# Down pieces with two consecutive rows to a partition, and gate and up columns read with a step of four

## The chip, the cores and the metric

One Trainium2 chip, of which the kernel uses one core. The metric is the device time of one execution in microseconds (us). The profile is one execution recorded by the hardware profiler. TensorE is called PE below (PEld is its weight load), VectorE DVE, ScalarE ACT, GpSimd POOL; SP is the engine that issues most DMAs.

## The reference

Two transformer blocks on 256 tokens of width 1024, all in float32. The part that matters here is the mixture of experts at the end of the first block: 32 experts, two for each token, a hidden width (FF) of 512.

```
a = xb @ w_gate[ex]                      # [rows, 1024] @ [1024, 512]
u = xb @ w_up[ex]                        # [rows, 1024] @ [1024, 512]
y = (jax.nn.silu(a) * u) @ w_down[ex]    # [rows, 512] @ [512, 1024]
```

Each y is weighted and added to its token's row. Before it stand attention, convolution and memory branches; after it comes the second block, with a state-space part, a gated delta rule part and a feed-forward part. The second block's context side (256 context tokens) doesn't depend on the first block.

## The kernel before, in words

The whole program is written by hand for each engine, with semaphores. All weights are streamed once from HBM through a ring in SBUF by DMAs that SP issues in one fixed order (`load`, L2940 to L2947). Before each load SP waits until the place that the piece goes to is free (`wait_freed`, L526).

The experts run between about 429 and 938 us of the span. They are interleaved with the context side of the second block by a schedule with hand-written costs (`mixed_schedule`, L160); each engine walks through it in this order. For each expert the weights come in six pieces of 1 MB: gate and up in halves (`ga`, `ua`, `gb`, `ub`; 4 of 8 row blocks each) and down in halves (`da`, `db`). Up to 14 pieces have a place: 8 in the ring, 6 in areas lent by other buffers (L26). A place comes free when PE has passed the piece's last matmul.

How a piece lies in HBM and SBUF (`unit_source`, L445): a gate or up half has, for partition p, rows 8p to 8p+3 or 8p+4 to 8p+7 of 512 numbers, so 8192 consecutive bytes of HBM to a partition. A down half of before has 256 consecutive rows of 1024 numbers; `load` splits them as `(k p)`, so that partition p gets rows p and 128+p, two runs of 4096 bytes.

PE's part for an expert, with up to 32 token rows (`experts_pe`, L1910):

- `wide(e, part)` (L1922): gate and up together. For each of 4 row blocks k and each j of 4, one matmul with a stationary of 32 columns (the tokens) and a moving operand of 2 x 128 columns: columns 128j to 128j+127 of gate and of up. Its result goes to partitions 32j to 32j+31 of one PSUM bank, so the four j use four different column groups of the array. An expert has 32 such matmuls in two halves.
- silu on ACT (L2041), the product on DVE (L2089), `turn(e)`: one 128 x 128 transpose. After it, partition c holds FF feature 128j + c of token r in column 32j + r.
- `down(e)` (L1949): for j in 0 to 3 and for four groups g of 256 output columns, a matmul with stationary `actT_e[:, .., 32j:32j+32]` and moving `w[:, j % 2, 256g:256g+256]`, again in four column groups. w is the view of `da` for j 0 and 1, and of `db` for j 2 and 3.

The profile counts each float32 matmul twice: two weight loads and two matmul instructions. So a half of `wide` stands there as x32. Of `down`, 16 matmuls stand as x32 as well.

```
for j in range(4):
    last = nc.tensor.matmul(wide.dst[CAP * j:CAP * (j + 1), 0:2 * P], hcT[:, q % 2, k, rows],
                            both[:, :, k % 4, j * P:(j + 1) * P], start=k == 0, stop=k == KD - 1)
```

Of the kernel before, what the change touches and what calls it, by code (L numbers as in the profile page):

```python
# [14 lines left out]
P = 128  # L15
D = 1024
KD = D // P
# [11 lines left out]
WIDE = 512  # L29
# [172 lines left out]
def two_block_kernel(nc, a, out):  # L202
# [3 lines left out]
    with ctx:  # L206
# [216 lines left out]
        def wait_drained(eng, key):  # L423
            _, bank, turn = order.at[key]
            eng.wait_ge(drained[bank], turn + 1)
# [19 lines left out]
        def unit_source(name):  # L445

            kind, i = name.rstrip("0123456789"), int(name[len(name.rstrip("0123456789")):] or 0)
            if name.startswith("w2"):
                kind, i = "w2", int(name[2:])
            if kind in ("ga", "gb", "ua", "ub"):  # L450
                half = slice(4 * (kind[1] == "b"), 4 * (kind[1] == "b") + 4)
                return [(a["w_gate" if kind[0] == "g" else "w_up"][0, i].rearrange("(p k) n -> p k n", p=P)[:, half, :], 4)]
            if kind in ("da", "db"):
                first = 256 * (kind == "db")
                return [(a["w_down"][0, i, first:first + 256, :], 2)]
            if kind == "in":
                return [(a["w_in"][0, :, i * WIDE:(i + 1) * WIDE], 8)]
            if kind == "mk":
                return [(a["w_mem_kv"][0, :, i * WIDE:(i + 1) * WIDE], 8)]
            if kind == "pa":  # L460
                return [(a["w_proj_attn"][0], 2)]
            if kind == "pc":
                return [(a["w_proj_conv"][0, 512 * i:min(512 * i + 512, 768), :], 4 if i == 0 else 2)]
            if kind == "pm":
                return [(a["w_proj_mem"][0], 4)]
            if kind == "wo":
                return [(a["w_out"][0, :, i * WIDE:(i + 1) * WIDE], 8)]
            if kind == "ad":
                return [(a["w_ada_2"][0, :, i * WIDE:(i + 1) * WIDE], 8)]
            first = {"xb": 1024, "q": 2592, "k": 3616, "v": 4640, "z": 0, "gt": 5664}  # L470
            if kind in first:
                c = first[kind] + i * WIDE
                return [(a["w_in_2"][0, :, c:c + WIDE], 8)]
            if kind == "cx":
                c = 1024 + i * 256 if i < 5 else 3616 + (i - 5) * 256
                return [(a["w_in_2"][0, :, c:c + 256], 8)]
            if kind == "w2":
                return [(a["w_out_2"][0, 512 * i:512 * i + 512, :], 4)]
            if kind in ("fg", "fu"):
                w = a["w_ffn_gate_2" if kind == "fg" else "w_ffn_up_2"]  # L480
                return [(w[0, :, i * WIDE:min((i + 1) * WIDE, FFN)], 8)]
            assert kind == "fd", name
            return [(a["w_ffn_down_2"][0, 512 * i:min(512 * i + 512, FFN), :], 4 if i < 5 else 2)]
# [5 lines left out]
        def unit_views(name):  # L489

            views, (home, offset) = [], slot_place(unit_slot[name])
            for src, tiles in unit_source(name):
                width = src.shape[-1]
                views.append(home[:, offset:offset + tiles * width].rearrange("p (k n) -> p k n", k=tiles))
                offset += tiles * width
            return views
# [8 lines left out]
        for n, name in enumerate(stream, -len(before_experts)):  # L505
            if name not in mixed_names:
                slots = oldest([(slot, slot + 1) for slot in range(0, SLOTS if name in before_experts else KEPT, 2)])
            else:
                usable = [*range(SLOTS), *(slot for slot in LENT if n < mixed_names.index(LENT[slot][1]))]
                if name[0] == "g":  # L510
                    pair = oldest([pair for pair in PAIRS if pair[0] in usable and pair[1] in usable])
                if name[0] in "gu":
                    slots = pair[0:1] if name[0] == "g" else pair[1:2]
                else:
                    slots = oldest([(slot,) for slot in usable])
            unit_slot[name] = slots[0]
            held_before[name] = [holder[slot] for slot in slots if slot in holder]
            for slot in slots:
                holder[slot], taken_at[slot] = name, n
            arrivals[slots[0]] += 16 * len(unit_source(name))  # L520
            landed_by[name] = arrivals[slots[0]]
            if name == mixed_names[-1]:
                mixed_last = dict(holder)
# [249 lines left out]
        def second_block_pe(pe, open_tile, unit, used, transposes, product, tokens_by_weights, split_product):  # L773
# [136 lines left out]
            def long_product(key, names, lhs, middle=None):  # L910

                banks = [open_tile((key, t, half), FOUR, closes_next=False) for t in range(NT) for half in range(2)]
                tiles = [sum(n for _, n in unit_source(name)) for name in names]

                def piece(n, j, w):
# [994 lines left out]
        def experts_pe(pe, open_tile, unit, used, transposes):  # L1910
# [11 lines left out]
            def wide(e, part):  # L1922
                q, rows = e // 4, slice(CAP * (e % 4), CAP * (e % 4) + CAP)
                if e % 4 == 0 and part == "a":
                    for half in range(2):
                        wait_drained(pe, ("hc", q, half))
                if part == "a":
                    wide.dst = open_tile(("gu", e), THREE, closes_next=False)
                unit(f"g{part}{e}")
                unit(f"u{part}{e}")  # L1930
                both = gate_and_up(part, e)
                for k in range(4) if part == "a" else range(4, KD):
                    for j in range(4):
                        last = nc.tensor.matmul(wide.dst[CAP * j:CAP * (j + 1), 0:2 * P], hcT[:, q % 2, k, rows],  # L1934
                                                both[:, :, k % 4, j * P:(j + 1) * P], start=k == 0, stop=k == KD - 1)
                if part == "a":
                    pieces_passed[0] += 1
                    last.then_inc(passed, 1)
                    unit_freed[f"ga{e}"] = unit_freed[f"ua{e}"] = passed, pieces_passed[0]
                else:  # L1940
                    order.close(("gu", e))
                    last.then_inc(filled, 1)
                    unit_freed[f"gb{e}"] = unit_freed[f"ub{e}"] = filled, order.at[("gu", e)][0] + 1
# [40 lines left out]
            for e in range(EXPERTS):  # L1984
                for part in "ab":
                    wide(e, part)
                    yield f"gate_up_{part} {e}"
                if e:
                    down(e - 1)
                    yield f"down {e - 1}"  # L1990
                turn(e)
                yield f"turn {e}"
                if e % 4 == 1:
                    if e // 4 + 1 < QUADS:
                        gather(e // 4 + 1)
                        yield f"gather {e // 4 + 1}"
                    if e // 4:
                        scatter(e // 4 - 1)
                        yield f"scatter {e // 4 - 1}"
# [4 lines left out]
        def gate_and_up(part, e):  # L2004
            g, u = unit_slot[f"g{part}{e}"], unit_slot[f"u{part}{e}"]
            if u < SLOTS:
                both = ring_flat[:, :].rearrange("p (s n) -> p s n", s=SLOTS)[:, g:u + 1:u - g, :]
            else:
                first, apart = LENT[g][0], LENT[u][0] - LENT[g][0]
                both = area[:, first:first + 2 * apart].rearrange("p (w n) -> p w n", w=2)[:, :, 0:SLOT]  # L2010
            return both.rearrange("p w (k n) -> p w k n", k=4)
# [978 lines left out]
```

## Time and profile before

| what | us |
|---|---|
| median of 3 runs | 1635.34 |
| lowest and highest run | 1632.17, 1636.71 |
| the profiled execution | 1635.62 |
| its span | 1633.9 |
| PE busy in the span | 1525.3 |
| DVE, ACT, POOL busy | 681.8, 381.7, 217.3 |

The span runs from the first to the last instruction that the profiler recorded; 1.7 us of the execution's time lie around it. Busy time of PE is modelled at the ends of matmuls, so a busy PE is not PE at its peak. The core's granted TensorE clock over the span was 0.979 of full speed. Two matmuls in different column groups of the array can run at the same time, and each then counts its own duration.

### The profile page before, as it was taken

What the parts mean: (1) busy time and instruction counts of PE and PEld (TensorE: products, weight loads), DVE (VectorE), ACT (ScalarE), POOL (GpSimd) and SP (SyncE); (2) the same over time, 40 slices, a digit from 0 to 9 for tenths busy, and PEclk for the clock granted to TensorE, in tenths of its full rate; (3) what the DMA queues carried; (4) which work ended last, traced back from release to release, by engine and by line L of the source; (5) the groups of instructions that cost most, each with busy time, mean ns of one, the idle gap of its engine ahead of it and who ended that gap; (6) DMA issues with size and microseconds to landing.
All of it is one profiled execution on the core that took longest, in us unless ns stands there. A gap on an engine that the chain in (4) does not pass through costs nothing.

```text
span 1633.9 us, 22997 instructions
## 1 busy us (share of the span) xinstructions
PE 1525.3 (93%) x9388; PEld 1042.4 (64%) x9388; DVE 681.8 (42%) x1450; ACT 381.7 (23%) x847; POOL 217.3 (13%) x364
## 2 busy tenths in 40 slices
PE   8999999999898797888998889999899999999997
PEld 4548655554676464456766578865578864888843
DVE  3206311432644343624444357777978752100003
ACT  1001154321421112332332132133443320100000
POOL 2000000000000000124223010001365520400000
PEclk9999999999999899899999899999999999999999
DMA  9444432664699999999999934432153422544431
GB/s 320 158 155 154 154 103 103 220 203 188 232 407 406 406 406 412 365 417 416 416 413 416 407 112 155 141 117 103 52 219 104 155 104 103 196 149 145 152 134 49
DMA packets 124205, 370.43 MB, mean 227 GB/s; under 512 B 10555, under 2 KB 26565, under 8 KB 107589
## 3 DMA queue, kind: packets, MB, share of 16 engines
q1 hardware_dynamic: 118352, 362.04, 58.5%
q0 software_dynamic: 1280, 6.29, 1.1%
q8 instruction: 76, 1.25, 0.3%
q10 hardware_dynamic: 4469, 0.62, 0.2%
q14 instruction: 28, 0.23, 0.0%
HBM read 367.89 MB, written 1.05 MB: 226 GB/s over the span
## 4 chain that ended last, share of the span: by engine, by line
PE 45%; DMA 6%; DVE 4%; ACT 1%; issue 1%; SPq 0%; DVEq 0%; ACTq 0%
PE psum L2139 28%; PE psum L666 7%; DMA ring<-in_w_down 3%; DMA ring<-in_w_up 3%; PE psum L1934 2%; PE psum L1956 1%; PE psum L2133 1%; PE psum L1975 1%; PE psum L692 1%; PE psum L1918 1%; PE psum L846 1%; PE psum L2295 1%; DVE ring L1378 0%; PE psum L825 0%; PE psum L863 0%
## 5 line engine op out<-in xcount | busy, mean ns | idle before, releaser
L2139 PE MATMUL psum<-ring,area 128*128 128x512 f32 (+1 forms) x1040 | 449.2, 590 | 5.3 <-DVE area L1401 2.0
L2139 PE MATMUL psum<-area,ring 128*128 128x256 f32 (+1 forms) x1856 | 395.8, 372 | 3.8 <-DMA ring<-in_w_in 2.1
L2139 PEld LDWEIGHTS psum<-area,ring 128*128 128x128 f32 x1856 | 339.4, 190 | 49.9 <-DMA ring<-in_w_in 2.8
L2139 PEld LDWEIGHTS psum<-ring,area 128*128 128x128 f32 x1040 | 196.9, 191 | 241.4 <-issue 239.0
L666 PEld LDWEIGHTS psum<-area 128*128 128x128 f32 x1216 | 140.9, 192 | 21.4 <-issue 15.9
L666 PE MATMUL psum<-area 128*128 128x128 f32 x1216 | 149.4, 279 | 4.3 <-ACT area L1083 4.1
L2420 ACT ACTIVATE area<-psum 128x512 f32<-128x512 f32 x108 | 61.4, 598 | 392.7 <-PE psum L2139 321.9
L1934 PE MATMUL psum<-ring,area 128*32 128x256 f32 x1760 | 112.2, 400 | 23.7 <-DMA ring<-in_w_up 23.7
L1934 PEld LDWEIGHTS psum<-ring,area 128*32 128x32 f32 x1760 | 57.3, 114 | 66.4 <-issue 38.1
L2133 PE MATMUL psum<-const,area 128*128 128x128 f32 (+2 forms) x507 | 79.8, 283 | 16.7 <-DVE area L2574 5.5
L1287 DVE SCALAR_TENSOR_TENSOR area<-area,cols 128x268 f32<-128x268 f32 (+1 forms) x186 | 91.6, 492 | 6.6
L2133 PEld LDWEIGHTS psum<-const,area 128*128 128x128 f32 (+2 forms) x507 | 62.5, 144 | 48.1 <-issue 22.4
L2139 PE MATMUL psum<-area 128*128 128x256 f32 (+3 forms) x352 | 69.6, 349 | 3.2 <-DVE area L1467 2.2
L1680 POOL TENSOR_TENSOR area<-area 128x1024 f32<-128x1024 f32 x4 | 9.8, 2462 | 468.4 <-DVE area L2553 468.4
L1956 PE MATMUL psum<-ring,area 128*32 128x256 f32 x848 | 55.3, 391 | 13.4 <-DMA ring<-in_w_down 11.4
L1670 DVE TENSOR_TENSOR area<-psum,area 128x512 f32<-128x512 f32 x11 | 7.6, 692 | 143.7 <-PE psum L2139 143.7
L1045 ACT COPY area<-psum 128x256 f32<-128x256 f32 x62 | 23.1, 373 | 185.5 <-PE psum L2139 185.5
L2139 PEld LDWEIGHTS psum<-area 128*128 128x128 f32 (+1 forms) x352 | 56.3, 189 | 14.7 <-issue 5.5
L1285 DVE TENSOR_SCALAR area<-area,cols 128x268 f32<-128x268 f32 (+1 forms) x62 | 22.1, 356 | 94.4 <-ACT area L1045 94.4
L1083 ACT COPY area<-psum 128x512 f32<-128x512 f32 x88 | 50.5, 590 | 46.6 <-PE psum L666 41.3
L1635 DVE TENSOR_TENSOR area<-psum,area 128x512 f32<-128x512 f32 x8 | 5.5, 690 | 110.7 <-PE psum L2139 110.7
L1731 POOL TENSOR_TENSOR area<-area 128x120 f32<-128x120 f32 (+14 forms) x120 | 44.1, 368 | 51.5 <-ACT area L1107 42.8
(339 smaller groups left out, 1471.5 us busy)
## 6 DMA issues: line engine op xcount, KB each, us to landing
ring<-in_w_in SPq DMA_DIRECT2D x28, 2048.0 KB, 8.3
ring<-in_w_gate SPq DMA_DIRECT2D x55, 1024.0 KB, 15.0
ring<-in_w_up SPq DMA_DIRECT2D x55, 1024.0 KB, 15.3
ring<-in_w_down SPq DMA_DIRECT2D x53, 1024.0 KB, 15.5
ring<-in_w_ada SPq DMA_DIRECT2D x12, 2048.0 KB, 8.1
ring<-in_w_out SPq DMA_DIRECT2D x6, 2048.0 KB, 8.5
area<-in_w_down SPq DMA_DIRECT2D x11, 1024.0 KB, 17.0
ring<-in_w_ffn_gate SPq DMA_DIRECT2D x5, 2048.0 KB, 7.9
```

The lines of the kernel that those rows point to most:

```text
L666: last = nc.tensor.matmul(dst[:, i * P:(i + 1) * P], lhs(4 * h + i), rhs(4 * h + i), start=True, stop=True)
L692: nc.tensor.matmul(dst, blk16, b["spread"][wide_of(m)][:, rows, :, lo:hi], start=True, stop=True).then_inc(filled, 1)
L1045: nc.scalar.copy(dst, src).then_inc(drain_of(key), 1)
L1083: nc.scalar.copy(dst[:, 4 * h:4 * h + 4, :], src).then_inc(drain_of((key, m, h)), 1)
L1285: link(v.tensor_scalar(dst, src, w, None, ALU.mult))
L1287: link(v.scalar_tensor_tensor(dst, src, w, dst, ALU.mult, ALU.add))
L1731: link(g.tensor_tensor(tmp[:, 0:n, :], rep[:, left, :, j], Y[:, j:j + 1, :].to_broadcast([P, n, GDN_HEADS]), ALU.mult))
L1934: last = nc.tensor.matmul(wide.dst[CAP * j:CAP * (j + 1), 0:2 * P], hcT[:, q % 2, k, rows], both[:, :, k % 4, j * P:(j + 1) * P], start=k ...
L1956: last = nc.tensor.matmul(dst[CAP * g:CAP * (g + 1), 0:256], actT_e[:, e % 2, CAP * j:CAP * (j + 1)], w[:, j % 2, g * 256:(g + 1) * 256], ...
L2133: last = nc.tensor.transpose(t[0:width, j * P:j * P + rows], src, ident[0:rows, 0:rows])
L2139: last = nc.tensor.matmul(dst, lhs(k), rhs(k), start=first and k == 0, stop=final and k == count - 1)
L2420: nc.scalar.activation(dst, src, func).then_inc(drain_of(key), 1)
```

## The change

A down half now has two of every four consecutive rows: partition p gets rows 4p and 4p+1 (`da`) or 4p+2 and 4p+3 (`db`), 8192 consecutive bytes to a partition. Down then needs FF feature 4c + j on partition c of the j-th stationary. To get this, the j-th matmul of `wide` reads columns j, j+4, j+8, ... of gate and of up, where it read 128 consecutive ones. The order of the float32 sums over FF features changes, the features don't.

```
@@ -451,8 +451,8 @@
             if kind in ("da", "db"):
-                first = 256 * (kind == "db")
-                return [(a["w_down"][0, i, first:first + 256, :], 2)]
+                first = 2 * (kind == "db")
+                return [(a["w_down"][0, i].rearrange("(p k) n -> p k n", p=P)[:, first:first + 2, :], 2)]
@@ -1932,7 +1932,7 @@
                 for k in range(4) if part == "a" else range(4, KD):
                     for j in range(4):
                         last = nc.tensor.matmul(wide.dst[CAP * j:CAP * (j + 1), 0:2 * P], hcT[:, q % 2, k, rows],
-                                                both[:, :, k % 4, j * P:(j + 1) * P], start=k == 0, stop=k == KD - 1)
+                                                both[:, :, k % 4, j:WIDE:4], start=k == 0, stop=k == KD - 1)
```

## Rows read from the trace of the kernel before

**Rows 1.** The page, the span in 40 slices of 40.8 us: PE and DMA

```profile
PE   8999999999898797888998889999899999999997
DMA  9444432664699999999999934432153422544431
```

**Rows 2.** Windows: us, busy (count) by engine, PEclk, DMA share, GB/s

```profile
429.00:938.00 509.00, 446.26 (x4589) 307.02 (x4582) 219.47 (x489) 131.38 (x328) 72.44 (x150) 0.96 0.99 399
...
683.00:938.00 255.00, 222.70 (x2471) 155.17 (x2461) 105.03 (x227) 69.81 (x160) 68.25 (x148) 0.96 1.02 414
```

**Rows 3.** PE's waits for DMAs of experts, 429 to 940 us: total, times, longest

```profile
PE psum L1934 <- DMA ring<-in_w_up: 23.7, 14, 3.5
PE psum L1956 <- DMA ring<-in_w_down: 11.4, 12, 1.4
...
PE psum L1934 <- DMA area<-in_w_up: 5.2, 3, 3.9
PE psum L1956 <- DMA area<-in_w_down: 2.8, 2, 1.4
```

**Rows 4.** The chain that ended last, where the experts end: start, us, what

```profile
878.32 18.50 DMA ring<-in_w_down
...
914.53 17.82 DMA ring<-in_w_down
...
932.40 1.98 PE psum L1956 x16
```

**Rows 5.** SP's own waits, whole span: total, times, longest

```profile
SPq L2947 <- PE psum L1934: 211.8, 41, 21.9
...
SPq L2947 <- PE psum L1956: 87.4, 33, 14.0
```

**Rows 6.** The page: packets of the whole span, and the down pieces' issues

```profile
DMA packets 124205, 370.43 MB, mean 227 GB/s; under 512 B 10555, under 2 KB 26565, under 8 KB 107589
...
ring<-in_w_down SPq DMA_DIRECT2D x53, 1024.0 KB, 15.5
...
area<-in_w_down SPq DMA_DIRECT2D x11, 1024.0 KB, 17.0
```

**Rows 7.** DMA of four windows, in order 691:695, 692:696, 700:704, 836:840

```profile
DMA packets 408, 1.63 MB, mean 407 GB/s; under 512 B 21, under 2 KB 21, under 8 KB 400
...
DMA packets 413, 1.64 MB, mean 411 GB/s; under 512 B 21, under 2 KB 21, under 8 KB 406
...
DMA packets 237, 1.69 MB, mean 422 GB/s; under 512 B 31, under 2 KB 31, under 8 KB 31
...
DMA packets 235, 1.70 MB, mean 424 GB/s; under 512 B 28, under 2 KB 28, under 8 KB 28
```

**Rows 8.** Timeline around 600 us: start, us, engine, line, op

```profile
601.00 1.93 PE L1934 MATMUL psum<-ring,area 128*32 128x256 f32 x32
...
602.75 1.91 PE L1956 MATMUL psum<-ring,area 128*32 128x256 f32 x32
...
610.52 3.72 PE L2139 MATMUL psum<-area 128*128 128x256 f32 x16 [0.99 <-DMA area<-in_w_in]
```

**Rows 9.** Line 1934 of the source, pieces in the ring: ns min/median/max

```profile
L1934 PE MATMUL psum<-ring,area x1760: 376/379/636, 428.8 to 923.9; 128*32 128x256 f32 x196
```

**Rows 10.** Five DVE lines of the source: ns min/median/max

```profile
L1378 DVE TENSOR_TENSOR area<-area,const x32: 366/374/1127, 708.6 to 886.8; 128x128 f32<-128x128 f32 x32
...
L2089 DVE TENSOR_TENSOR area<-psum,area x32: 280/292/293, 439.6 to 924.7; 128x128 f32<-128x128 f32 x32
...
L1410 DVE TENSOR_TENSOR area<-psum,area x8: 691/691/692, 879.7 to 1276.9; 128x512 f32<-128x512 f32 x8
...
L2811 DVE SCALAR_TENSOR_TENSOR area<-x,stats,area x2: 2007/2012/2018, 399.8 to 401.6; 128x1024 f32<-128x1024 f32 x2
...
L1650 DVE SCALAR_TENSOR_TENSOR area<-x,stats,area x2: 1285/1285/1285, 1381.2 to 1394.9; 128x1024 f32<-128x1024 f32 x2
```

## The prediction, made before the change was run

> **What bounds the kernel now.** I read the slices first. PE is busy in nearly all of them, DMA only in slices 11 to 22, from about 450 to 940 us [rows 1]. That is the stretch of the experts, and the only one that the change touches: both edited lines act on expert pieces. The windows then show two limits side by side there: DMA share 0.99 at 399 GB/s, and PE busy for 446.3 of 509 us [rows 2]. PE's waits say what its idle time is: 23.7 + 11.4 + 5.2 + 2.8 = 43.1 us of waiting for gate-and-up and for down pieces to land [rows 3]. The chain of the stretch's last part runs through two landings of down pieces, 18.5 and 17.8 us, and then through `down`'s matmuls [rows 4]. So DMA is the bound and PE is close behind it, 43 us of slack in 509. The two are tied: SP itself waits 211.8 us for PE to pass `wide` and 87.4 us for `down` [rows 5], while enough pieces are in flight to keep the DMA engines full. Behind the stretch PE is the bound, and what shifts its end shifts the end of the kernel by as much.
>
> **Part one, the down pieces.** There are 53 + 11 = 64 pieces of 1 MB [rows 6]. Each had 256 runs of 4096 bytes and gets 128 of 8192; 16384 packets become 8192. What that is worth can be read: the first two windows hold almost nothing but 4 KB packets (408 less 21 small and 8 large ones in the first), the other two almost nothing but 8 KB packets, and they moved 407 and 411 GB/s against 422 and 424 [rows 7]. 64 pieces are 67.1 MB: at 409 GB/s 164.1 us, at 423 GB/s 158.6 us. The gain is 5.5 us if all of it lies in the bound, and it can be hidden down to 0 where PE and not DMA sets the pace. A loss I exclude: the 8 KB packets of the last two windows come from gate and up pieces, runs of 8 KB with 16 KB from one to the next, which is just the layout that down gets. SP issues 64 DMAs as before, to the same places behind the same waits, so no queue is passed and nothing new waits. Down's own matmuls read `w[:, j % 2, 256g:...]`, consecutive as before, and the transpose and the stationaries are untouched: nothing for these.
>
> The Trainium skill ("DMA: Bandwidth & Descriptors", Specifications) has line rate from 512 bytes up; by it this part would give 0 and not 5.5 us, and the windows of 407 and 422 GB/s speak against it.
>
> **Part two, the stepped columns.** 32 experts x 32 matmuls = 1024, which stand as 2048 instructions (1760 in the ring [rows 9] and the rest in lent areas). Each moved 256 columns; it still does, but each number now lies 16 bytes from the one before it. The four matmuls of a k run side by side: 32 instructions take 1.93 us, so a group of four takes 241 ns [rows 8] although one has a duration of 379 ns [rows 9]. An unpacked 128x256 instruction takes 3.72 / 16 = 233 ns [rows 8]. So each of the four streams gets a column every 241 / 256 = 0.94 ns, and all of them together every 0.24 ns. There are 512 groups, 123 us.
>
> No row shows a moving operand with a step. From below the cost is 0; a gain I exclude, as the same numbers are multiplied in the same count of instructions. The nearest rows are DVE's on the same memory. L1378 reads one operand with a step of 8 numbers: 374 ns for 128 columns. L2089 reads consecutively: 292 ns. L1410, the same over 512 columns, takes 691 ns, so a consecutive column costs (691 - 292) / 384 = 1.04 ns, and the stepped one (374 - 292) / 128 = 0.64 ns more, 1.68 ns. L2811, which writes with such a step, against L1650: (2012 - 1285) / 1024 = 0.71 ns more [rows 10]. If a stream of PE gets a stepped number each 1.68 ns, a group takes 256 x 1.68 = 430 ns and 512 groups cost 512 x (430 - 241) = 97 us. From above, the step could cost the running side by side: four instructions one after another, 4 x 233 = 932 ns a group, 512 x 691 = 354 us. I take the 97 us: it is from the only rows that show a step, and lies between the two ends. It is an estimate, since DVE's reader need not be PE's.
>
> The Trainium skill ("Advanced Engine Details and Errata", Memory Cachelines) speaks against the change: SBUF is read in 16-byte lines, full speed takes at least two hits on a line, and a new line at each access is penalized. By that rule the cost is above 0, and no row here shows its size on PE.
>
> **The sum.** PE's slack in the stretch covers the first 43.1 us of it [rows 3]; the rest is on the path, for PE then never waits for a piece. 97 - 43 = +54 us. The 5.5 us of DMA are then worth nothing, as DMA is no longer late; late next is PE itself, and SP waits longer for places. Some more may be covered by the clock, which was 0.96 in the stretch [rows 2] and should be full with a PE that has no gaps. The profiled execution took 1635.62 us, 1.7 around its span of 1633.9, and stands 0.3 us above the median; on the median the sum gives 1635.3 + 54 = 1689 us.
>
> **The rivals.**
>
> Forecast, each stream slowed by itself: chance 0.36. With a factor of 1.4 to 2.5 on the 123 us (49 to 185 us more, less 43 to 50) the time is 1640 to 1775.
>
> A, the four streams share one reader: chance 0.15. Each stepped number then takes a read of its own where a consecutive one came with its neighbours, and the groups come near the upper end: 354 - 43 = +311, 1946 us. For it: four streams together take a number every 0.24 ns, seven times DVE's stepped rate. Against it: nothing shows a shared reader.
>
> B, the other side, the step is free on PE: chance 0.35. Each stream needs a number only every 0.94 ns, slower than one each cycle of PE's 2.4 GHz, so its reader may have time to spare. Then only part one is left: 2.5 us (the pieces that land while PE is late hide theirs) to 5.5 us, 1630 to 1633, most likely 1631. It decides below a factor of about 1.35, where the extra 43 us are eaten up. The Trainium skill ("SBUF — State Buffer", Door 1, on cachelines) says that one can step over 4 fp32 for free, and by that rule this is what would happen; the DVE rows bear it out only in part, as their step is 8.
>
> C, a small cost within the slack, a factor of 1.1 to 1.35: chance 0.10. Waits for DMA turn into matmul time, and the time stays within 1630 to 1638.
>
> D, packets stay as they are, because a row is still split at 4 KB, and the step is free: chance 0.04. 1635.
>
> **Numbers.** The likeliest is the forecast, 1689 us, in its own range 1640 to 1775. The range that should hold 8 in 10 must reach both B at 1628 (1635.3 - 5.5, and the runs' spread of 2 us) and A at 1946, for A and the gap between 1775 and it hold more than 0.15. A measurement of this kernel tells some 0.3%, 4.9 us, from no change. Faster by more takes B's upper end and something for the clock: 0.20. Within it: the rest of B, C and D, 0.28. Slower: forecast and A, with a rest of C, 0.52.
>
> **What would show it.** Packets: some 116000 in all with 91200 under 8 KB, against 124205 and 107589; that is right in all cases but D. A half of `wide`, 1.93 us in the timeline before: 3.4 us in the forecast, 7.5 in A, 1.93 in B. PE's waits for DMAs in the stretch: near 0 in the forecast and A, near 40 us in B. The stretch's GB/s: about 399 x 509 / 563 = 361 in the forecast, above 400 in B. The DVE and ACT lines should be as before. I would be wrong if PE's matmul durations stay at 379 ns, or if they grow and the end doesn't move by the growth less about 43 us; or if the time is lost in `down`, which I left at nothing.

## The result and the profile after

The changed kernel takes 1689.8 us (median of 6 runs, 1685.0 to 1694.2) against 1635.7 before (6 runs): ratio 1.0327, 95% interval 1.0307 to 1.0347. It is slower by 3.3%, 54 us. Three of its six runs lie at 1685.0 to 1685.8 us with a granted clock of 0.993 and three at 1693.8 to 1694.2 with 0.987, so that the median lies between two groups; what sets one or the other wasn't tried. The profiled execution took 1685.83 us with a span of 1684.1, 50 us more than the span before.

All of it lies in the stretch of the experts. Up to 429 us both traces are alike. From there the experts end at about 990 us, where they ended at 938; what follows takes 694 us, where it took 696. The window of the stretch after the change (columns as in [rows 2]):

```profile
429.00:990.00 561.00, 547.38 (x4595) 310.74 (x4594) 217.62 (x491) 132.34 (x330) 72.38 (x150) 0.99 0.91 362
```

Against 509 us in [rows 2], the stretch is 52 us longer. PE's busy time rose by 101 us to 547.4 and its idle time fell from 63 to 14 us. The DMA share went from 0.99 to 0.91 and the rate from 399 to 362 GB/s: DMA is no longer the bound. DVE, ACT and POOL do what they did.

The line of the source whose matmuls read with a step, after the change, and `down`'s, which don't, after and then before (ns min/median/max):

```profile
L1934 PE MATMUL psum<-ring,area x1760: 616/632/657, 429.8 to 982.8; 128*32 128x256 f32 x196
```

```profile
L1956 PE MATMUL psum<-ring,area x848: 377/379/404, 478.5 to 987.9; 128*32 128x256 f32 x170
```

```profile
L1956 PE MATMUL psum<-ring,area x848: 376/379/636, 469.5 to 933.7; 128*32 128x256 f32 x170
```

The median of L1934 went from 379 [rows 9] to 632 ns; L1956 stayed at 379. The timeline near 600 us shows what that is for halves of `wide`:

```profile
618.16 3.81 PE L1934 MATMUL psum<-ring,area 128*32 128x256 f32 x32
621.77 1.93 PE L1956 MATMUL psum<-ring,area 128*32 128x256 f32 x32
```

3.81 us where it was 1.93 [rows 8]. The duration of one instruction includes its tail, which overlaps the next; the fair measure is from the start of the half to the start of what follows, 621.77 - 618.16 = 3.61 us, or the pieces of the chain that ended last:

```profile
958.70 3.74 PE psum L1934 x32
962.44 1.98 PE psum L666 x16
964.42 3.74 PE psum L1934 x32
968.16 1.73 PE psum L1956 x32
...
979.71 3.75 PE psum L1934 x32
```

Before, a half of `wide` at full clock stood in the chain with 1.86 us:

```profile
907.03 1.86 PE psum L1934 x32
```

No DMA stands in this part of the chain; before, two landings of down pieces made up most of its end [rows 4]. PE's waits in the stretch name no DMA any more, where expert pieces alone stood for 43.1 us [rows 3]. The longest are (us in total, times, longest):

```profile
PE psum L692 <- DVE area L1366: 4.5, 1, 4.5
PE psum L1956 <- issue: 2.2, 1, 2.2
PE psum L643 <- DVE area L1442: 2.2, 1, 2.2
```

The page shows that part one took effect: 124205 - 8192 = 116013 packets, and 16384 fewer of them under 8 KB [rows 6]:

```profile
DMA packets 116013, 370.43 MB, mean 220 GB/s; under 512 B 10555, under 2 KB 26565, under 8 KB 91205
```

### The profile page after: what moved, and what is told of

It is laid out like the page before. It is cut to its first block, busy times and chain, and to the rows that moved or that the text cites. A ratio compares the mean times of both kernels' runs of the same rounds, so it can differ in the third digit from the quotient of the medians.

```text
span 1684.1 us, 22997 instructions
## 1 busy us (share of the span) xinstructions
PE 1624.8 (96%) x9388; PEld 1045.4 (62%) x9388; DVE 678.8 (40%) x1450; ACT 381.3 (23%) x847; POOL 216.7 (13%) x364
## 2 busy tenths in 40 slices
DMA packets 116013, 370.43 MB, mean 220 GB/s; under 512 B 10555, under 2 KB 26565, under 8 KB 91205
## 4 chain that ended last, share of the span: by engine, by line
PE 52%; DVE 4%; ACT 1%; issue 1%; DVEq 0%; ACTq 0%
PE psum L2139 27%; PE psum L666 9%; PE psum L1934 7%; PE psum L1956 2%; PE psum L2133 1%; PE psum L1975 1%; PE psum L692 1%; PE psum L1918 1%; PE psum L846 1%; PE psum L2295 1%; DVE ring L1378 0%; PE psum L825 0%; PE psum L863 0%; DVE area L1366 0%; ACT area L1070 0%
## 5 line engine op out<-in xcount | busy, mean ns | idle before, releaser
L1934 PE MATMUL psum<-ring,area 128*32 128x256 f32 x1760 | 208.1, 631 | 0.0
L1934 PEld LDWEIGHTS psum<-ring,area 128*32 128x32 f32 x1760 | 59.8, 125 | 116.2 <-issue 113.5
L2089 DVE TENSOR_TENSOR area<-psum,area 128x128 f32<-128x128 f32 x32 | 9.3, 291 | 152.4 <-ACT area L2041 152.4
L1670 DVE TENSOR_TENSOR area<-psum,area 128x512 f32<-128x512 f32 x11 | 7.6, 692 | 143.7 <-PE psum L2139 143.7
L1956 PE MATMUL psum<-ring,area 128*32 128x256 f32 x848 | 51.9, 381 | 3.1 <-issue 2.2
L2041 ACT ACTIVATE area<-psum 128x128 f32<-128x128 f32 x32 | 8.8, 276 | 194.4 <-PE psum L1934 194.3
```

The costliest lines, as they stand in the source:

```text
L1956: last = nc.tensor.matmul(dst[CAP * g:CAP * (g + 1), 0:256], actT_e[:, e % 2, CAP * j:CAP * (j + 1)], w[:, j % 2, g * 256:(g + 1) * 256], ...
```

## The experiments

Each starts from the kernel before. The expectations were written before the kernels ran; times of the kernel before are from the same chip and job. e4, e5 and e11 compute the whole reference. In the others the columns that `wide` reads and the rows that `down` multiplies don't belong to the same FF features, so that only their times say something.

**e1_rows_only: the down pieces alone.**

```
-                first = 256 * (kind == "db")
-                return [(a["w_down"][0, i, first:first + 256, :], 2)]
+                first = 2 * (kind == "db")
+                return [(a["w_down"][0, i].rearrange("(p k) n -> p k n", p=P)[:, first:first + 2, :], 2)]
```

> Part one alone: down pieces with two consecutive rows to a partition, gate and up read consecutively as before (so FF features of act and of w_down don't match in this kernel). Theory (the 8 KB packets are worth the difference of 422 to 424 against 407 to 411 GB/s, up to 5.5 us): 2.5 to 5.5 us faster than before, ratio 0.9966 to 0.9985; packets 116013. Rival (line rate is the same at 4 KB and 8 KB, and what the trace showed was chance): ratio 1.000, within 0.05%. In both, a half of wide takes 1.93 us, and PE's waits for landings stay near 40 us.

Measured: 1632.87 us against 1636.36, ratio 0.9983 (0.9974 to 0.9992). That is 2.8 us by the ratio, with 1.3 to 4.3 us in its interval; L1934 stays at 379 ns. The larger packets do give something, less than the 5.5 us of the sum. PE's four waits for expert pieces [rows 3] are 21.2 + 10.9 + 5.1 + 3.1 = 40.3 us, against 43.1; the longest of them, L1934 on the ring, has 21.2 against 23.7. The rival, no gain at all, is outside the interval.

**e2_step_only: the stepped columns alone.**

```
-                                                both[:, :, k % 4, j * P:(j + 1) * P], start=k == 0, stop=k == KD - 1)
+                                                both[:, :, k % 4, j:WIDE:4], start=k == 0, stop=k == KD - 1)
```

> Part two alone: gate and up columns read with a step of four, down pieces as before (FF features don't match). Theory (the stepped read alone makes the change slower, PE is then the bound and the 8 KB packets are worth nothing behind it): the time of the changed kernel, 1690 us within 2 us, MATMUL of line 1934 at 632 ns, no waits for landings. Rival (part one and two interact, for example PE runs into the landings again with the slower 4 KB packets): 1693 to 1696 us, with 3 to 6 us of PE waits for landings.

Measured: 1692.0 us, ratio 1.0331 (1.0313 to 1.0349), L1934 at 632 ns, and no waits for landings. The whole change had 1.0327 (1.0307 to 1.0347). So the step alone makes the loss. What the 8 KB packets are worth behind it is less than these times can tell: the intervals span some 6 us, more than the 2.8 of e1. In the two traces PE names no landing with either packet size, and L1934's last matmul starts at 984.3 us here and at 982.8 in the changed kernel, 1.5 us apart.

**e3_step_two, e9_pairs, e8_step_eight: what is it about the step?** Three ways to read 128 columns that aren't consecutive, down pieces as before. The moving operands, in turn:

```
both[:, :, k % 4, 256 * (j // 2) + j % 2:256 * (j // 2) + 256:2]
both[:, :, k % 4, :].rearrange("p w (q r s) -> p w r q s", s=2, r=4)[:, :, j, :, :]
both[:, :, k % 4, :].rearrange("p w (q s r) -> p w r s q", s=2, r=4)[:, :, j, :, :]
```

> Only the step is changed: columns with a step of two, 8 bytes from one to the next, so that two of the numbers read lie in each 16 bytes; down pieces as before (FF features don't match). Theory by 16-byte lines that want two hits: free, MATMUL of line 1934 at 379 ns, time that of before, 1635 us. Rival (whatever isn't consecutive is read at half rate): 632 ns and 1690 us. A third outcome, a duration between the two, would mean a cost by number of lines touched per column: 464 ns and 1640 us or so.

> Columns in pairs of neighbours with 32 bytes from one pair to the next: four different 16-byte lines for every eight columns, two numbers of each line read one after the other (down pieces as before, FF features don't match). Theory (a stream is slowed where each number read lies in another 16 bytes than the one before it, and nearly free with two in a line, as with the step of two): MATMUL of line 1934 between 379 and 390 ns, a half of wide 1.93 to 2.05 us, 1636 to 1640 us. Rival (what counts is how far the read moves in the memory, 32 bytes for two columns here as with a step of four): 630 ns and 1690 us.

> Columns with a step of eight, 32 bytes from one to the next (first those of offset j, then those of j + 4; down pieces as before, FF features don't match). Theory of 16-byte lines: one number of each line is used at a step of four and of eight alike, so MATMUL of line 1934 at 632 ns and 1690 us as with four. Rival (the cost grows with the distance, or by banks that a step of eight meets more often): above 700 ns and above 1720 us.

Line 1934 of the source in the three, in the same order:

```profile
L1934 PE MATMUL psum<-ring,area x1760: 385/388/637, 429.9 to 926.7; 128*32 128x256 f32 x196
```

```profile
L1934 PE MATMUL psum<-ring,area x1760: 390/392/635, 429.4 to 924.9; 128*32 128x256 f32 x196
```

```profile
L1934 PE MATMUL psum<-ring,area x1760: 624/641/661, 429.7 to 990.0; 128*32 128x256 f32 x196
```

A step of two lengthens an instruction by 9 ns and pairs of neighbours with a hop by 13 ns; a step of eight by 262 ns, a step of four by 253. As pieces of the chain a half of `wide` takes 1.95, 1.97 and 3.81 us in the three, against 1.86 before and 3.74 with a step of four: 5% and 6% more, and about double. Single runs took 1638.35, 1633.25 and 1696.18 us, beside 1636.4, 1636.4 and 1637.2 before. One run each says only that the first two are near the kernel before and the third is far from it. The pairs pass over the same 32 bytes for two columns as the step of four does, and are nearly free: the mean distance isn't what counts. In the two cheap patterns every second number lies within 8 bytes of the last one and in the same 16 bytes; in the two dear ones none does. The Trainium skill ("SBUF — State Buffer", Specifications) has 16-byte lines, and at least two hits on a line for full bandwidth; these durations agree with it. Whether it is the line of 16 bytes or the hop of at most 8 that counts isn't shown: no run reads two neighbours from two different lines.

**e5_serial, e6_serial_step, e7_pair_step: one reader for all, or one for each stream?** The loops over j and k are exchanged, so that matmuls of one column group follow each other; then the same with the step; then the step with two column groups taken together.

```
-                for k in range(4) if part == "a" else range(4, KD):
-                    for j in range(4):
+                for j in range(4):
+                    for k in range(4) if part == "a" else range(4, KD):
```

```
+                for pair in (0, 2):
+                    for k, j in [(k, j) for k in (range(4) if part == "a" else range(4, KD)) for j in (pair, pair + 1)]:
```

> The whole reference in the layout of before, with the loops over j and k of wide exchanged: four matmuls in a row go to one column group, so that the four streams run one after another and not side by side. It is the base for the next kernel. Both theories: a group of four at 4 x 233 = 932 ns or so, a half of wide at 7.4 us, PE the bound: 512 x 691 = 354 us more than before less 43 to 65 of slack, 1925 to 1945 us. If matmuls of one column group overlap anyway, less.

> The serial order with the stepped columns (step four; down pieces as before, so FF features don't match). Theory 1, the four streams share one reader that gives a stepped number each 0.45 ns: one stream alone needs one each 0.91 ns, so nothing is added: a half of wide as in the serial kernel with consecutive columns, time the same within 3 us. Theory 2, each stream has its own reader and gets a stepped number each 1.8 ns: a half of wide doubles to 14.9 us or so, and the time grows by 64 x 7.4 = 470 us.

> Stepped columns with two streams side by side: j 0 and 1 for all k, then j 2 and 3 (down pieces as before, FF features don't match). Theory 1 (one shared reader, a stepped number each 0.45 ns): two streams need one each 0.45 ns, just what it gives: a half of wide at 2 x 1.86 = 3.7 to 3.9 us, as with four streams stepped, time about 1690. Theory 2 (one reader each, a number each 1.8 ns): a half of wide at 7.4 to 7.8 us and some 1925 us.

A half of `wide` in the timeline of each, in the same order:

```profile
617.05 4.59 PE L1934 MATMUL psum<-ring,area 128*32 128x256 f32 x32
```

```profile
701.70 9.19 PE L1934 MATMUL psum<-ring,area 128*32 128x256 f32 x32
```

```profile
793.00 5.60 PE L1934 MATMUL psum<-ring,area 128*32 128x256 f32 x32
```

They took 1730.7, 2005.2 and 1772.5 us, one run each. The size that both theories gave the serial kernel was wrong: 4.59 us and not 7.4. The loop order doesn't make the four streams run one by one; the next column group starts while the one before it is still at work. The end of a half in that kernel shows it, with the last matmuls of L1934 in between those of L1956:

```profile
632.90 0.38 PE L1934 MATMUL psum<-ring,area 128*32 128x256 f32 x1
632.93 0.39 PE L1956 MATMUL psum<-ring,area 128*32 128x256 f32 x3
633.12 0.38 PE L1934 MATMUL psum<-ring,area 128*32 128x256 f32 x1
633.15 0.39 PE L1956 MATMUL psum<-ring,area 128*32 128x256 f32 x3
633.34 0.38 PE L1934 MATMUL psum<-ring,area 128*32 128x256 f32 x1
```

Here one stream starts an instruction each 0.22 us (632.90, 633.12, 633.34). With the step, where the end of one half (from the lent area) meets the beginning of the next (from the ring):

```profile
604.03 0.64 PE L1934 MATMUL psum<-area 128*32 128x256 f32 x1
604.48 0.63 PE L1934 MATMUL psum<-ring,area 128*32 128x256 f32 x1
604.49 0.63 PE L1934 MATMUL psum<-area 128*32 128x256 f32 x1
604.93 0.63 PE L1934 MATMUL psum<-ring,area 128*32 128x256 f32 x1
604.94 0.63 PE L1934 MATMUL psum<-area 128*32 128x256 f32 x1
```

Each of the two streams starts one each 0.45 us (604.48, 604.93; 604.03, 604.49, 604.94). With four side by side a group takes 3.74 / 8 = 0.47 us. So a stepped stream gets 256 columns in 0.45 to 0.47 us whether one other or three others run beside it, where a consecutive one takes 0.22 to 0.23. The half doubles from 4.59 to 9.19 us in the serial order as it does from 1.86 to 3.74 in the kernel's own. A shared reader (theory 1) that gives a stepped number each 0.45 ns passes the 32 x 256 of a half in 3.7 us and would have left the serial half at 4.59; it is excluded. For the two-group order theory 2 named 7.4 to 7.8 us and theory 1 3.7 to 3.9; 5.60 is neither, as the two pairs overlap at their border like the groups above, and by itself it decides nothing. It has no consecutive counterpart.

**e10_step_in_a_only: how much does the slack cover?** The step only in the first half of `wide`:

```
+                                                (both[:, :, k % 4, j:WIDE:4] if part == "a" else both[:, :, k % 4, j * P:(j + 1) * P]), start=k == 0, stop=k == KD - 1)
```

> The step of four only in the first half of wide (row blocks 0 to 3), the second half consecutive: half of the added matmul time, 32 x 1.87 = 60 us (FF features don't match and are mixed within gate and up). Theory, slack covers the first part of what is added: by the 43 us of waits for landings that I took in the prediction, +17 us, 1653 us; by the 65 us that the changed kernel showed (119.7 us added, 54 us longer), -5 to +3 us, about 1636 us; since slack that lies where nothing is added can't cover it, somewhat more than the second figure, 1638 to 1648. Rival, no cover but a fixed share of the added time lost (54 of 119.7): +27 us, 1663 us.

Measured: 1650.6 us against 1636.4, ratio 1.0078 (1.0059 to 1.0097), 13 us, with 10 to 16 in its interval. Of the first 60 us of added matmul time 47 are covered; of the second 60 us (54 - 13 = 41 us longer) only 19. A fixed share is excluded: the first half would then cost 27. So is the +17 us of a slack of 43; the 2 to 12 us that I allowed for one of 65 are within the interval, with the median just above them. The step in the second half of `wide` alone was not run, so that the place of the added time may have a part in it. PE's waits show slack not yet used up, 4.6 + 2.3 us for landings:

```profile
PE psum L1934 <- DMA ring<-in_w_up: 4.6, 5, 2.1
...
PE psum L1956 <- DVE area L2069: 4.4, 1, 4.4
...
PE psum L1956 <- DMA ring<-in_w_down: 2.3, 2, 1.4
```

**e4_turned_by_dve and e11_two_rows_step_two: the larger packets without the price.** In the first, `wide` reads consecutively; DVE's product writes its columns permuted, and DVE's 32 x 32 transpose puts feature 4c + j where down wants it, so PE's transpose and ACT's copy go.

```
+                v.tensor_tensor(act_e[:, e % 2, :].rearrange("p (i q) -> p q i", i=4), src[:, P:2 * P].rearrange("p (q i) -> p q i", i=4),
+                                silu_e[:, e % 2, :].rearrange("p (q i) -> p q i", i=4), ALU.mult).then_inc(drain_of(key), 1)
+                wait_drained(eng, key)
+                v.transpose(actT_e[:, e % 2, :], act_e[:, e % 2, :]).then_inc(s["act_turned"], 1)
```

> The whole reference, with the 8 KB rows of down and consecutive columns in wide: the product on DVE writes its columns permuted (a step of 32 numbers), and a DVE transpose of 32 x 32 blocks takes the place of PE's transpose and ACT's copy. Theory: PE loses 32 transposes of 0.26 us and keeps its rate, DMA gains up to 5.5 us: ratio 0.995 to 0.998 to the kernel before. Rival (DVE's queue, which also has the context side's work, makes the activations late, as a stepped write takes some 0.1 us and the transpose 0.3 us more there): ratio 1.000 to 1.005, with PE waits for DVE before line 1956 of more than 5 us.

In the second, `da` keeps rows 0 to 255 and `db` 256 to 511, but with two consecutive ones to a partition, and a step of two suffices:

```
-                return [(a["w_down"][0, i, first:first + 256, :], 2)]
+                return [(a["w_down"][0, i, first:first + 256, :].rearrange("(p k) n -> p k n", p=P), 2)]
...
-                                                both[:, :, k % 4, j * P:(j + 1) * P], start=k == 0, stop=k == KD - 1)
+                                                both[:, :, k % 4, 256 * (j // 2) + j % 2:256 * (j // 2) + 256:2], start=k == 0, stop=k == KD - 1)
```

> The whole reference with 8 KB packets for down and a step of two in place of four: da holds rows 0 to 255 and db rows 256 to 511, each with two consecutive rows to a partition, and the j-th matmul reads every second column of one half of gate and up. Theory (the step of two costs 9 ns an instruction, about 0.08 us a half of wide and 5 us of PE time in all, hidden by the slack, while the packets give the 3.5 us that they gave alone): ratio 0.997 to 0.999 to the kernel before, 1632 to 1635 us; packets 116013. Rival (the 5 us of PE are on the path): ratio 1.000 to 1.002.

Measured: the first 1632.55 us against 1636.36, ratio 0.9975 (0.9965 to 0.9986); the second 1633.4 against 1636.4, ratio 0.9986 (0.9977 to 0.9995). Both are as expected, faster than both kernels, by 4.1 and 2.3 us by their ratios. Of the first one's 4.1 us, the packets alone (e1) give 2.8; the intervals overlap, so that the missing transposes are worth anything isn't shown. In it DVE's queue made next to nothing late: PE's waits before `down` (line 1952 there) name landings only, and its weight loads there waited for DVE once, 0.8 us.

```profile
PE psum L1952 <- DMA ring<-in_w_down: 10.1, 11, 1.5
...
PE psum L1952 <- DMA area<-in_w_down: 3.3, 3, 1.4
```

## Why the prediction was right, and where it wasn't

**Bound and place.** As predicted, the experts' stretch was bound by DMA with PE close behind, and became PE's: waits for landings gone, 362 GB/s (361 predicted), the end shifted by 52 us in the trace and everything behind it with it (50 us more in all).

**The mechanism.** Each stream is slowed by itself, and by nearly what DVE's rows gave: 0.45 us for 256 stepped columns is 1.76 ns each, against the 1.68 taken from DVE [rows 10]. Theory 1 of e6 was rival A, and fell. Rival B (the step is free) and C (hidden by the slack) fell with the 632 ns, D with the packet count. The rule that B cites, by which one can step over 4 fp32 for free, doesn't hold for this matmul: the measurement, twice the time at a step of four, decides.

That DVE's figure came so near holds some luck. Of the rows it was read from, only L1378 has a step of 8 numbers, and it differs from L2089 also in where its operands lie; L2811, said to write "with such a step", writes with a step of 128 numbers (its output is viewed as `q (k p) -> q p k`). Neither has the step of four that PE reads with.

**The terms.** The price and the cover were both mis-sized, and the two errors nearly cancel; that 1689 met 1689.8 so closely is luck, the more so as none of the six runs took that time. The price in the text is "512 x (430 - 241) = 97 us": halves of `wide` went from 1.86 us, the chain's figure before at full clock, to 3.74, which is 64 x 1.88 = 120 us. A group takes 468 ns, not 430, and had taken 232 rather than 241. The cover, "PE's slack in the stretch covers the first 43.1 us", was 120 - 54 = 66 us. In the two profiled executions, where the stretch is 52 us longer, it was 68. Most of what made it up can be read there. PE's idle time fell by 49 us: the 43.1 us of waits for expert pieces, 3.1 us of waits for context pieces, which I had left out, and 3 us of others. PE's busy time rose by 101 us and not by 120, mainly by the clock: the granted clock of the stretch went from 0.96 to 0.99, both near the 2.4 GHz level, with less time at 1.2 GHz once PE's gaps were gone. In the groups of both stretches (busy us, mean ns), L1934 before and after:

```profile
L1934 PE MATMUL psum<-ring,area 128*32 128x256 f32 x1760 | 112.2, 400 | 23.7 <-DMA ring<-in_w_up 23.7
...
L1934 PE MATMUL psum<-area 128*32 128x256 f32 x288 | 19.1, 409 | 5.2 <-DMA area<-in_w_up 5.2
```

```profile
L1934 PE MATMUL psum<-ring,area 128*32 128x256 f32 x1760 | 208.1, 631 | 0.0
...
L1934 PE MATMUL psum<-area 128*32 128x256 f32 x288 | 34.5, 633 | 0.0
```

Before, L1934's mean of 400 ns lies above its median of 379; after, mean and median are alike. It was busy 112.2 + 19.1 = 131.3 us before, 8 more than its 64 halves at 1.93 us, and 208.1 + 34.5 = 242.6 after, no more than 64 x 3.81. PE's other groups were busy for 7 us less in all, `down`'s for 67.0 and then 63.2; the 3 us left are tails that overlap the next group. That the lower clock came with the gaps shows in the kernel before, where a half of `wide` behind a wait took 2.70 us and not 1.93:

```profile
703.45 2.70 PE L1934 MATMUL psum<-ring,area 128*32 128x256 f32 x32 [3.21 <-DMA ring<-in_w_up]
```

The windows from 549 to 569 us, before and after, show the same in the granted clock, 0.84 and 1.00, beside PE busy for 16.51 and 20.00 of 20 us:

```profile
549.00:569.00 20.00, 16.51 (x149) 10.78 (x141) 6.40 (x15) 2.64 (x8) 0.00 (x0) 0.84 1.01 412
```

```profile
549.00:569.00 20.00, 20.00 (x164) 10.77 (x162) 6.92 (x16) 3.18 (x10) 0.00 (x0) 1.00 1.02 413
```

The prediction had named the clock and put no figure to it. e10 bears out that the cover is a slack that runs out, not a share.

**Part one.** That it would be worth nothing behind the step fits the traces of e2 and of the whole change, neither of which has a wait for a landing in the stretch; their times are too coarse to show it. Alone it gives 2.8 us (1.3 to 4.3), not the 5.5 of the sum, but within the 0 to 5.5 that was allowed.

**Down.** Left at nothing, rightly: 379 ns before and after.

## What to carry to other kernels

Read PE's moving operand so that neighbours come in twos at least: a step of 8 bytes or pairs with a hop made a half of `wide`, float32 matmuls in column groups, 5 to 6% longer; a step of 16 bytes doubled it. If a layout for larger packets wants a permutation, look for one with a step of two, or do it where a small tensor passes an engine with time to spare; weigh what the packets give (0.2% here) before paying with the bound's neighbour. A price above the slack counts only for what is above it, and here the slack was more than the waits in the list: 46 us of waits for landings and another 22, most of it clock, as in the 2.70 us half behind a wait.

## What the hardware showed that I had not expected

- Matmuls to one column group keep 0.22 us from start to start, but a later group starts before the earlier one's are done, although they are issued in order: with four in a row to each group a half took 4.59 us, not 7.4.
- A stepped write on DVE, in e4's product, took 382 ns against 292 consecutive (medians): 0.70 ns more for each of 128 columns, near the 0.64 and 0.71 worked out from [rows 10]. Its step is 32 numbers; theirs are 8 and 128.
